# One transformer block with routed experts on one core: the modulation's shift moved into the token copies, small work moved between engines

### Which function is being tuned?

```python
y = jnp.concatenate([y_rwkv, y_fox], axis=-1) @ w_out[l]
x = x + gate1[:, None, :] * y
h = modulate(rms_norm(x, norm2_g[l]), shift2, scale2)     # h*(1+scale) + shift
x = x + gate2[:, None, :] * moe_ffn(h, w_router[l], b_router[l], w_gate_up[l],
                                    b_gate_up[l], w_down[l], b_down[l])
return rms_norm(x, final_g)
...
# moe_ffn: logits -> top 4 -> softmax gates; tokens sorted by expert into blocks
gu = xblk @ w_gate_up[e] + b_gate_up[e]
gate = jnp.minimum(gu[:, :D_EXPERT], SWIGLU_LIMIT)
up = jnp.clip(gu[:, D_EXPERT:], -SWIGLU_LIMIT, SWIGLU_LIMIT)
act = gate * jax.nn.sigmoid(SWIGLU_ALPHA * gate) * (up + 1)
return act @ w_down[e] + b_down[e]
```

### What was edited?

Rows of h2 are now only scaled, both by ScalarE, and the shift, turned to columns by TensorE (`shT`), is added by VectorE where an item's tokens are copied to xT. GpSimd's product of bdn goes to VectorE, its four scalings for gate2q to ScalarE, its addition of the shift goes away; the broadcast of the shift (`shift2`) is replaced by an eight-row load (`shrow`). The root of yinv is taken before the copy of mrows. The identity products `open_out` and some bank numbers are placed anew; two memsets move ahead.

```diff
-            free = {..., 8: (S("h2_ready"), TT + 1), ...
+            free = {..., 8: (S("tiles_ready"), 7), ...
@@ GpSimd
+            pool.dma_start(shrow[:, :], mod_d[D:2 * D].rearrange("(r p) -> r p", p=P)).then_inc(S("late_in"), 16)
-            pool.wait_ge(S("late2_in"), 16 * 8)
-            step(g.tensor_tensor(bdn[:, :], bdn[:, :], gate2[:, :], ALU.mult))
-            for j in range(CT):
-                rows = slice(j * CAP, (j + 1) * CAP)
-                ins = g.tensor_scalar(gate2q[rows, :], gate2[rows, j * NQ:(j + 1) * NQ], 1.0 / ALPHA, None, ALU.mult)
...
-            g.tensor_tensor(h2[:, 1, :], h2[:, 1, :], shift2[:, :], ALU.add).then_inc(S("h2_ready"), 1)
@@ ScalarE
+            root(yinv, T, 3)
             act_e.wait_ge(S("mod_mm"), 1)
             a.activation(mrows[:, :], bank[0][0:NROWS, :], ACT.Copy).then_inc(S("mrows_ready"), 1)
             act_e.wait_ge(S("mrows_ready"), 1)
             act_e.dma_start(mod_d.rearrange("(r n) -> r n", n=NC), mrows[:, :]).then_inc(S("mod_out"), 16)
-            root(yinv, T, 3)
...
+            def scale_rows(t):
+                act_e.wait_ge(S("rms_ready"), 3 + 2 * t)
+                act_e.wait_ge(S("h2_T"), 2 * t + 2)
+                act_e.wait_ge(S("h2p_ready"), 2 * t + 2)
+                a.activation(h2[:, t, :], h2[:, t, :], ACT.Copy, scale=rs2[:, t:t + 1]).then_inc(S("h2_ready"), 1)
...
             a.activation(texp[:, :, :], texp[:, :, :], ACT.Exp).then_inc(S("texp_ready"), 1)
+            act_e.wait_ge(S("late2_in"), 16 * 8)
+            for j in range(CT):
+                rows = slice(j * CAP, (j + 1) * CAP)
+                i = a.activation(gate2q[rows, :], gate2[rows, j * NQ:(j + 1) * NQ], ACT.Copy, scale=1.0 / ALPHA)
+            i.then_inc(S("tiles_ready"), 1)
...
-            def take_xT(i):
-                act_e.wait_ge(S("xT_mm"), i + 1)
-                a.activation(xT[:, :, :, :].rearrange("p b q c -> p (b q c)"), bank[3][:, 0:T], ACT.Copy)\
-                 .then_inc(S("xT_ready"), 1)
             def take_scat(i):
                 act_e.wait_ge(S("st_mm"), i + 1)
+                act_e.wait_ge(S("xT_ready"), i + 2)
@@ VectorE
-            step(v.reciprocal(rs2[:, 0:1], rs2[:, 0:1]))
-            shift_rows(0)
+            v.reciprocal(rs2[:, 0:1], rs2[:, 0:1]).then_inc(S("rms_ready"), 1)
+            dve.wait_ge(S("late2_in"), 16 * 8)
+            tt(bdn[:, :], bdn[:, :], gate2[:, :], ALU.mult).then_inc(S("tiles_ready"), 1)
             add_router_rows(3)
             add_mix(3)
+            dve.wait_ge(S("x1_ready"), 4)
+            v.memset(evy[:, :], 0.0).then_inc(S("turned"), 1)
+            v.memset(scat[:, :], 0.0).then_inc(S("scat_ready"), 1)
...
+            v.tensor_copy(shT[:, :, :], bank[5][:, NE:NE + KT].rearrange("p (q b) -> p b q", b=2))
...
-            v.memset(evy[:, :], 0.0).then_inc(S("turned"), 1)
-            v.memset(scat[:, :], 0.0).then_inc(S("scat_ready"), 1)
+            def take_xT(i):
+                dve.wait_ge(S("xT_mm"), i + 1)
+                tt(xT[:, :, :, :].rearrange("p b q c -> p (b q) c"),
+                   bank[3][:, 0:T].rearrange("p (b q c) -> p (b q) c", b=2, q=CT),
+                   shT[:, :, :].rearrange("p b q -> p (b q)").unsqueeze(2).to_broadcast([P, 2 * CT, CAP]), ALU.add)\
+                    .then_inc(S("xT_ready"), 1)
...
                 act(i, body)
+                take_xT(i + 1)
@@ TensorE
-            pe.wait_ge(S("h2T_ready"), 3)
-            open_out(1)
+            open_out(0)
             route(1).then_inc(S("router_mm"), 1)
             pe.wait_ge(S("late2_in"), 16 * 8)
-            pe.wait_ge(S("ms_ready"), 3)
+            pe.wait_ge(S("h2T_ready"), 4)
             for r in range(16):
                 i = tr(bank[1][:, r * NE:(r + 1) * NE], bgu[:, pairs(r % 4, r // 4 * NC)], ident[0:NE, 0:NE])
             i.then_inc(S("bias_T"), 1)
-            open_out(0)
+            pe.wait_ge(S("tdiff"), 1)
+            open_out(1)
+            open_out(2)
             pe.wait_ge(S("sel_ready"), 1)
...
                 .then_inc(S("rank_mm"), 1)
+            open_out(3).then_inc(S("x1_taken"), 1)
             pe.wait_ge(S("sel_ready"), 2)
-            open_out(2)
-            open_out(3).then_inc(S("x1_taken"), 1)
```

More of the change, by code:

```diff
@@ L118, in build @@
         slots = both("slots", [P, CAP])
+        shT = both("shT", [P, 2, CT])
         base = both.at
@@ L244, in build @@
         gate1 = at_slot(6, "gate1", [P, D])
-        shift2 = at_slot(9, "shift2", [P, D])
+        shrow = at_slot(9, "shrow", [KT, P])
         scale2 = at_slot(8, "scale2", [P, D])
@@ L419, in _ @@
                 load_dn(sp, 0, u, 0)
-            free = {17: (S("wo_mm"), 4), 6: (S("x1_ready"), 4), 8: (S("h2_ready"), TT + 1), 14: (S("bias_T"), 1),
+            free = {17: (S("wo_mm"), 4), 6: (S("x1_ready"), 4), 8: (S("tiles_ready"), 7), 14: (S("bias_T"), 1),
                     12: (S("router_mm"), 1), 4: (S("x1_taken"), 1), 0: (S("init_mm"), 1), 2: (S("items_ready"), 5)}
@@ L538, in _ @@
             pool.wait_ge(S("mod_out"), 16)
-            for n, t in enumerate((gate1, scale2, shift2)):
-                row = (0, 2, 1)[n]
+            for n, t in enumerate((gate1, scale2)):
+                row = (0, 2)[n]
                 pool.dma_start(t[:, :], mod_d[row * D:(row + 1) * D].partition_broadcast(P))\
@@ L806, in take_h2 @@
                 a.activation(h2T[:, 4 * n:4 * n + 4, t * P:(t + 1) * P],
-                             bank[(0, 1, 5, 0)[2 * t + n]][:, :].rearrange("p (k t) -> p k t", k=4), ACT.Copy)\
+                             bank[(0, 1, 0, 1)[2 * t + n]][:, :].rearrange("p (k t) -> p k t", k=4), ACT.Copy)\
                  .then_inc(S("h2T_ready"), 1)
@@ L823, in _ @@
             take_h2(1, 0)
+            scale_rows(0)
             take_h2(1, 1)
@@ L826, in _ @@
             a.activation(x1q[:, NC:D], x1[:, 1, NC:D], ACT.Square, accum_out=ss2[:, 2:3]).then_inc(S("ss_ready"), 1)
[L827 to L831, removed]
+            act_e.wait_ge(S("ms_ready"), 3)
+            a.activation(rs2[:, 1:2], ss2[:, 1:2], ACT.Sqrt).then_inc(S("rms_ready"), 1)
+            scale_rows(1)
             act_e.wait_ge(S("tdiff"), 1)
             a.activation(texp[:, :, :], texp[:, :, :], ACT.Exp).then_inc(S("texp_ready"), 1)
+            act_e.wait_ge(S("late2_in"), 16 * 8)
[3 more added lines that the diff above has]
+            i.then_inc(S("tiles_ready"), 1)
             act_e.wait_ge(S("gT_mm"), 1)
@@ L869, in item @@
                 sigmoid(i)
-                take_xT(i + 1)
                 take_scat(i)
@@ L879, in _ @@
             take_xg(0)
-            take_xT(0)
             act_e.wait_ge(S("init_mm"), 1)
@@ L1238, in add_mix @@
                 tt(x1[:, t, cols], x1[:, t, cols], xtmp[:, 1, :], ALU.add).then_inc(S("x1_ready"), 1)
[L1240 to L1245, removed]
             for n in range(2):
@@ L1254, in _ @@
             dve.wait_ge(S("rms_ready"), 2)
-            step(v.reciprocal(rs2[:, 0:1], rs2[:, 0:1]))
-            shift_rows(0)
+            v.reciprocal(rs2[:, 0:1], rs2[:, 0:1]).then_inc(S("rms_ready"), 1)
+            dve.wait_ge(S("late2_in"), 16 * 8)
+            tt(bdn[:, :], bdn[:, :], gate2[:, :], ALU.mult).then_inc(S("tiles_ready"), 1)
             add_router_rows(3)
             add_mix(3)
+            dve.wait_ge(S("x1_ready"), 4)
+            v.memset(evy[:, :], 0.0).then_inc(S("turned"), 1)
+            v.memset(scat[:, :], 0.0).then_inc(S("scat_ready"), 1)
             dve.wait_ge(S("ss_ready"), TT + 2)
             step(ts(ss2[:, 1:2], ss2[:, 1:2], 1.0 / D, NORM_EPS, ALU.mult, ALU.add))
-            dve.wait_ge(S("late2_in"), 16 * 8)
             dve.wait_ge(S("consts"), 6)
             dve.wait_ge(S("shw_mm"), 1)
-            step(tt(shw[:, :], bank[1][:, 0:NE], brt[:, :], ALU.add))
+            v.tensor_copy(shT[:, :, :], bank[5][:, NE:NE + KT].rearrange("p (q b) -> p b q", b=2))
+            step(tt(shw[:, :], bank[5][:, 0:NE], brt[:, :], ALU.add))
             dve.wait_ge(S("ss_ready"), TT + 3)
             stt(ss2[:, 1:2], ss2[:, 2:3], 1.0 / D, ss2[:, 1:2], ALU.mult, ALU.add).then_inc(S("ms_ready"), 1)
-            dve.wait_ge(S("rms_ready"), 3)
+            dve.wait_ge(S("rms_ready"), 4)
             v.reciprocal(rs2[:, 1:2], rs2[:, 1:2]).then_inc(S("rms_ready"), 1)
-            dve.wait_ge(S("rms_ready"), 4)
+            dve.wait_ge(S("rms_ready"), 5)
             dve.wait_ge(S("router_mm"), 1)
@@ L1326, in _ @@
             i.then_inc(S("biasT_ready"), 1)
+            take_xT(0)
             dve.wait_ge(S("rank_mm"), 2)
@@ L1330, in _ @@
             dve.wait_ge(S("biasT_ready"), 1)
-            dve.wait_ge(S("tiles_ready"), 6)
+            dve.wait_ge(S("tiles_ready"), 7)
             K = KSTEPS
@@ L1427, in invert @@
             def invert(t):
-                dve.wait_ge(S("rms_ready"), 5 + t)
+                dve.wait_ge(S("rms_ready"), 6 + t)
                 step(v.reciprocal(rs3[:, t:t + 1], rs3[:, t:t + 1]))
@@ L1839, in turn_h2 @@
```

(22 more changed lines are left out.)

### Where does the old version spend its time?

The page is one execution under the profiler, slowest core; times in us unless marked ns, Lnnn a source line. Parts: engine busy times, 40 slices in busy tenths (PEclk is TensorE's granted clock), DMA queues, the critical chain, the costliest instruction groups (busy, mean ns, idle before and its releaser), DMA issues.

```text
span 1279.6 us, 28615 instructions
## 1 busy us (share of the span) xinstructions
PE 1082.8 (85%) x11083; PEld 516.1 (40%) x11084; DVE 306.7 (24%) x816; ACT 198.4 (16%) x444; POOL 111.9 (9%) x216
## 2 busy tenths in 40 slices
PE   3988999979997667766999999996769799969997
PEld 1776877735442111112444444441113244414443
DVE  0245344448221000001221122210001012212112
ACT  2330123332110000000111111110001011101112
POOL 8100002023010000000000010000000000000000
PEclk9998999989998786777999999997779799979999
DMA  9646334797999999999999989999999999999765
GB/s 349 227 164 225 106 130 173 284 303 271 386 422 422 422 422 422 422 422 422 422 422 422 422 344 423 422 422 422 422 422 422 422 422 422 422 422 422 308 265 212
DMA packets 81280, 457.27 MB, mean 357 GB/s; under 512 B 7054, under 2 KB 8176, under 8 KB 31936
## 3 DMA queue, kind: packets, MB, share of 16 engines
q1 hardware_dynamic: 74704, 417.91, 80.5%
q10 hardware_dynamic: 4976, 33.10, 6.3%
q0 software_dynamic: 1568, 5.80, 1.5%
HBM read 455.72 MB, written 1.07 MB: 357 GB/s over the span
## 4 chain that ended last, share of the span: by engine, by line
PE 48%; SPq 20%; DMA 18%; DVE 8%; issue 3%; ACT 2%; ACTq 1%; DVEq 0%
PE bank L1935 17%; SPq L366 15%; DMA raw<-in_w_gate_up 10%; PE bank L1948 9%; PE bank L1497 7%; DMA dn<-in_w_down 5%; SPq L370 4%; PE bank L1908 2%; DMA odd<-in_w_gate_up 2%; PE bank L1820 2%; PE bank L1957 2%; DMA raw<-in_w_ada 1%; DVE aT L1392 1%; PE bank L1462 1%; DVE gated L1377 1%
## 5 line engine op out<-in xcount | busy, mean ns | idle before, releaser
L1935 PE MATMUL bank<-raw,xT 128*32 128x512 f32 x1600 | 219.8, 680 | 82.3 <-DMA raw<-in_w_gate_up 70.3
L1935 PE MATMUL bank<-odd,xT 128*32 128x512 f32 x1664 | 213.2, 652 | 40.2 <-DMA odd<-in_w_gate_up 40.2
L1377 DVE TENSOR_TENSOR gated<-bank,bias_i 128x256 f32<-128x256 f32 x51 | 21.6, 424 | 614.4 <-PE bank L1957 614.4
L1935 PEld LDWEIGHTS bank<-raw,xT 128*32 128x32 f32 x1600 | 49.7, 115 | 237.1 <-DMA raw<-in_w_gate_up 142.2
L842 ACT ACTIVATE evg<-bank 128x512 f32<-128x512 f32 x51 | 30.5, 597 | 739.6 <-PE bank L1935 739.6
L580 POOL TENSOR_TENSOR gatehot<-onehot,gates 128x128 f32<-128x128 f32 x102 | 54.9, 557 | 881.2 <-PE bank L1924 869.5
L1935 PEld LDWEIGHTS bank<-odd,xT 128*32 128x32 f32 x1664 | 54.9, 113 | 181.8 <-issue 93.8
L1948 PE MATMUL bank<-raw,aT 128*32 128x256 f32 x2016 | 119.7, 380 | 9.4 <-DVE aT L1392 6.3
L1497 PE MATMUL bank<-hT,raw 128*128 128x256 f32 (+1 forms) x496 | 115.5, 392 | 2.2 <-ACT hT L633 2.2
L1497 PEld LDWEIGHTS bank<-hT,raw 128*128 128x128 f32 (+1 forms) x496 | 94.2, 193 | 21.3 <-issue 4.1
L1948 PEld LDWEIGHTS bank<-raw,aT 128*32 128x32 f32 x2016 | 62.4, 110 | 59.9 <-DVE aT L1392 16.3
(11 more groups left out here) (404 smaller groups left out, 852.3 us busy)
## 6 DMA issues: line engine op xcount, KB each, us to landing
raw<-in_w_gate_up SPq DMA_DIRECT2D x128, 1024.0 KB, 28.6
odd<-in_w_gate_up SPq DMA_DIRECT2D x128, 1024.0 KB, 26.5
raw<-in_w_down SPq DMA_DIRECT2D x49, 1024.0 KB, 27.3
dn<-in_w_down SPq DMA_DIRECT2D x48, 1024.0 KB, 28.7
raw<-in_w_down ACTq DMA_DIRECT2D x31, 1024.0 KB, 9.0
raw<-in_w_ada SPq DMA_DIRECT2D x12, 2048.0 KB, 9.1
raw<-in_w_in SPq DMA_DIRECT2D x7, 2048.0 KB, 12.8
raw<-in_w_out SPq DMA_DIRECT2D x2, 2048.0 KB, 9.2
```

Source lines behind the costliest of these rows:

```text
L1377: body.step("gate", tt(gated[:, :, :, :], turned[:, :, 0:2, :], bias_i[:, :, 0:2].unsqueeze(3).to_broadcast([P, 4, 2, CAP]), ALU.add))
L1935: g = mm(bank[0][j * CAP:(j + 1) * CAP, :], xT[:, u % 2, u // 2, :], gu_slab(u, p)[:, j * NC:(j + 1) * NC], start=u == 0, stop=u == KT - 1)
```

### How fast was the old version?

| | |
|---|---|
| time, median of 3 | 1282.84 us (1281.08 to 1282.91) |
| profiled execution | 1281.37 us, span 1279.6 us |
| TensorE busy | 1082.8 us (85%) |
| VectorE, ScalarE, GpSimd busy | 306.7, 198.4, 111.9 us |
| moved by DMA | 457.27 MB, mean 357 GB/s |
| GB/s in slices of 32 us, from 224 to 384 us | 284, 303, 271, 386, 422 |

### What was predicted before the run?

The prediction took the expert-weight stream, and the item loop that frees its buffers, to set the end by when they start. Terms of 3.5, 1 and 2.5 us made 7 us; the forecast was 1275.5 us, between 1271 and 1280.

### Did it help?

The kernel now needs 0.55% less time.

The kernel takes 1273.72 us, median of 20 runs (1270.04 to 1280.42), against 1281.15 us for the kernel before in as many (1277.09 to 1282.91). The ratio is 0.9945 (95% interval 0.9933 to 0.9958): 7.1 us faster, between 5.4 and 8.6. The profiled execution took 1272.97 us, its span is 1271.2 us. Sixteen of the 20 runs lie between 1270 and 1276 us and four between 1279.5 and 1280.5; what sets those four apart was not looked into.

The account below looks back on a forecast made before the run.

Parts of the forecast that it names:

- the earlier root: Root of yinv ahead of the copy of mrows: 3.3 us, about 1 us more if the clock holds; 3.5 us taken.
- the router's stage: From the router to the item loop: 1 us without GpSimd's pass beside VectorE, 2.5 us from identity products and memsets.
- one term of 1 us: Router: VectorE's 1.64 us addition should cost 0.7 us without GpSimd's pass beside it; 1 us gained.
- The identity products: Between ranks and gates' turning, one of two remains: gT some 2 us earlier; with 0.5 us fewer VectorE memsets, 2.5 us.
- The feared delay of the ranks: Two identity products put ahead of the ranks delay them by up to 2.4 us at the low clock.
- What reaches the end: Whatever brings the first item's start forward should reach the kernel's end nearly whole; together 7 us.
- The side it might have ended on: Ranks delayed, expert 1's fifth load waiting for gate2q, a new VectorE copy per item: 1286 us; slower had chance 0.05.

### Why was the prediction right, and where it was not?

The forecast was 1275.5 us, between 1271 and 1280; the kernel took 1273.72. Its sum was 7 us, 3.5 for the earlier root and 3.5 for the router's stage, and the kernel became 7.1 us faster (5.4 to 8.6). Taken from the 1282.84 us then known, 7 us give 1275.84, so the 1275.5 stands 0.3 us beside its own sum. The parts were less exact than the whole: one term of 1 us brought nothing, a gain of 1.8 us was not foreseen, and the root's term was too small. That the total still agrees to 0.1 us is luck.

**The main cause** is that the stream of expert weights gets going sooner and without a gap. Two things do this. The root of yinv, which the products on yinv wait for, no longer stands behind a copy on ScalarE that has to wait for TensorE: moved alone, in the kernel before, it took the time from 1281.53 to 1275.29 us. And in the router's stage the buffers of expert 1 are released fast enough: in the 24 us from the first of these loads DMA moves 401 GB/s where it moved 337, and from there to the end the trace is 3.0 us shorter. The longest wait of SyncE's queue in this stretch, 6.9 us, was for the last of the identity products that copy x1 into PSUM and so free its buffer; it is 1.9 us now. The rest of the change without the root's move was 3.1 us faster than the kernel before. The two parts measured singly come to 9.0 us, the whole to 7.1; the intervals (4.0 to 8.0, 1.5 to 4.7) allow it, and up to 1.7 us can lie in the clock of the large product behind the root, mix_r's first, which took 3.70 us in the trace with the root alone and 5.39 in that of the whole change.

**The root.** The step said 3.3 us for the wait that goes away and about 1 us if the clock did not fall; 3.5 was taken. The wait gave 3.2 us and the clock of the products on yinv 1.0 (1.47 us for 2.51): 4.2 us in the trace (46.2 to 42.0 us from yinv's input to the first load of expert 1), or 5.9 where mix_r's first product kept the higher clock as well. The mechanism was right and the term too small. The load of the root's table cost nothing once no other instruction stood between: it ran from 257.06 to 258.34 us, before the root's input was written at 259.44. The Trainium skill, "ScalarE: Activation LUTs", section "What ACT_TABLE_LOAD costs", gives 1283 ns for such a load; the traces agree with 1.28 us.

**GpSimd gone from beside VectorE.** The step said 1 us, from VectorE's addition to the rows of h2 that took 1.64 us beside GpSimd's product of bdn. The addition did fall to 0.69 us, but it brought nothing: the next transposes stood on TensorE behind the router's first products, which ended at 303.3 us while the rows were ready at 302.1. From VectorE's product just ahead of that addition to the logits it is 10.1 us, and it was 10.3. This term failed because it followed one engine's chain and left out the order of TensorE, which before had waited only 0.3 us for VectorE there. In its place came a gain that the prediction did not see: the conversion of the top indices, which had been held until GpSimd's addition of the shift ended, takes 0.17 us where it took 2.01. With a GpSimd pass of that length put back in the kernel after, it took 1.68 us again. The Trainium skill, "SBUF — State Buffer", section "Who interferes with whom", says that a VectorE cast in one of its two-port modes and a GpSimd instruction exclude each other for the whole instruction; the two ends, 0.03 us apart in both traces, agree. That this conversion ran in such a mode is not shown by a trace.

**The identity products.** The step said 2.5 us between the ranks (the matmuls that number each expert's tokens) and the loop, because one of the identity products behind them moves ahead. From the ranks' end to the gather it became 2.3 us shorter (4.97 to 2.64 us), so the term held. The feared delay of the ranks did come, 1.2 us behind the selection of the experts; but TensorE now stayed at the higher clock (1.00 granted from 308 to 312 us, where it was 0.50 from 316 to 320 us before), and the ranks' matmuls took 1.05 us where they had taken 2.34, which pays for it. In the one trace with two products put back behind the ranks, the loop started 4.5 us later after the logits, so the spread is worth more there than the shorter list behind the ranks: with it TensorE's mean clock in the 24 us from the first load is 1.00, and with the products put back it is 0.72. That execution took 1278.97 us, inside the range of the change's own runs, so its time by itself shows nothing.

**What reaches the end.** The prediction said that whatever brings the loop's start forward should reach the end nearly whole. This step was wrong. With the loop started over 3 us later and the loads left alone the kernel took 1273.37 us, as fast as the change itself; with the loads held back and the loop left alone it took 1279.19 us. From the loop's start at 318.29 us to 740 us DMA never stops (share 1.01, 422 GB/s), with work queued at the start, so a first item that starts 3.3 us later still frees its buffers in time. The stream is not quite as gapless as the forecast took it to be: near 750 us it idles for some 5.5 us, before the change (5.4) as after it. That the forecast came out in spite of this step is luck too: the same moves had advanced both starts.

**The side it might have ended on.** The fear that expert 1's fifth load would wait for gate2q was right as to the wait, 1.3 us on SyncE, and wrong as to its price: loads were queued ahead of it. VectorE's copy with the shift took 0.41 us in each item, and TensorE's gate-and-up products kept their mean lengths, 0.68 and 0.65 us; from the release of the first load to the end the kernel is 3 us shorter, not longer. What the new copy alone costs or saves was not tried.

### What carries over to other kernels?

Where a stream keeps DMA full for most of the kernel, here at 422 GB/s from about 320 to 1182 us but for one gap, ask of a change ahead of it first: when is the first buffer released, and does the queue of loads run dry after it. The compute loop can then start later for nothing, here by 3.3 us; how much more it would have borne was not tried. Before moving work off an engine, look at what stands next in the order of the engine that waits for it: a chain of one engine that becomes 1 us shorter gains no more than the wait of the next engine for it, here 0.3 us. An activation with a table of its own is cheap when the instruction ahead of it has ended early, and dear behind one that waits for another engine: here the load of 1.28 us was hidden in the first case, and in the second it stood, together with the wait, between the root and its finished input.

### What did the runs show of the hardware?

A VectorE conversion of 128x16 elements, 0.17 us by itself, took 2.01 and 1.68 us beside a GpSimd pass of 2.35 us over 128x1024 elements, and ended with it each time. ScalarE's table load ran as soon as the activation ahead of it had ended (257.04 us; the load from 257.06), before the input of the activation that needs it was written (259.44 us). TensorE's clock differed between traces whose code is the same up to that point: mix_r's first product took 3.70 us at a granted clock of 1.00 in three of the traces with the early root, and 5.4 us at 0.68 in the other three.
